# Adding a band term to attention biases: accumulating DMAs from GpSimd in place of VectorE adds

## The diff under test

DVE's eight adds of the mask to a bias are taken out. In their place POOL issues, for every head, a DMA that reads the mask from HBM and adds it to the bias buffer in SBUF, once the load of that bias has landed; its completion is counted by a semaphore for each of the three buffers. DVE's maximum of a head waits for that semaphore. The one-time load of the mask into SBUF and its tile are gone. The scores in pairs of heads, and the loads of the biases by ACT, are as before.

```diff
-        rstd1, mask = row_region()("rstd1", [P, LOC]), row_region()("mask", [P, LOC])
+        rstd1 = row_region()("rstd1", [P, LOC])
...
-        bias_masked, qk_done, max_done, exp_done = sem("bias_masked"), sem("qk_done"), sem("max_done"), sem("exp_done")
+        bias_masked = [sem(f"bias_masked{i}") for i in range(BIASES)]
+        qk_done, max_done, exp_done = sem("qk_done"), sem("max_done"), sem("exp_done")
...
             for u in range(UNITS):
                 if is_cut(u) and not lo_on_vector(u):
                     cut_lo(pool, nc.gpsimd, u, w_lo_pool)
+
+
+            for h in range(HEADS):
+                pool.wait_ge(bias_loaded[h % BIASES], 16 * (h // BIASES + 1))
+                nc.gpsimd.dma_start(bias_of(h), a["mask"], accum_op=ALU.add).then_inc(bias_masked[h % BIASES], 16)
...
-            act.dma_start(mask[:], a["mask"]).then_inc(mask_loaded, 16)
...
                     h = n - MEM_ITEMS
-                    dve.wait_ge(bias_masked, h + 1)
+                    dve.wait_ge(bias_masked[h % BIASES], 16 * (h // BIASES + 1))
...
-            def mask_bias(h):
-                if h == 0:
-                    dve.wait_ge(mask_loaded, 16)
-                dve.wait_ge(bias_loaded[h % BIASES], 16 * (h // BIASES + 1))
-                nc.vector.tensor_tensor(bias_of(h), bias_of(h), mask[:], ALU.add).then_inc(bias_masked, 1)
...
-            for h in range(BIASES):
-                mask_bias(h)
...
-                if BIASES < n <= HEADS:
-                    mask_bias(n - 1)
```

More of the change, by code:

```diff
@@ L440, in program @@
         row_sum_done, s_hi_done, s_lo_done = sem("row_sum_done"), sem("s_hi_done"), sem("s_lo_done")
-        mem_loaded, gates_loaded, mask_loaded, gains_loaded = (
-            sem("mem_loaded"), sem("gates_loaded"), sem("mask_loaded"), sem("gains_loaded"))
+        mem_loaded, gates_loaded, gains_loaded = sem("mem_loaded"), sem("gates_loaded"), sem("gains_loaded")
         bias_loaded = [sem(f"bias_loaded{i}") for i in range(BIASES)]
```

## The computation

```python
def chunked_attention(q, k, v, rel_bias, w_o):
    ...
    scores = jnp.einsum("bcqhd,bckhd->bhcqk", q, kb,
                        preferred_element_type=jnp.float32) * (ATT_HEAD_DIM ** -0.5)
    ...
    bias = rel_bias.astype(jnp.float32)[:, rel_idx]
    key_pos = jnp.arange(nc)[:, None] * CHUNK + jnp.arange(BAND)[None, :] - LEFT_CHUNKS * CHUNK
    valid = (key_pos >= 0)[None, None, :, None, :]
    scores = jnp.where(valid, scores + bias[None, :, None], MASK_VALUE)
    p = jax.nn.softmax(scores, axis=-1).astype(v.dtype)
```

## Baseline

| what | value |
|---|---|
| timed runs | 753.51 and 770.13 us, median 761.82 us |
| the profiled execution's own time | 753.82 us |
| its span on the slowest core | 752.0 us (all cores 749.1 to 752.0) |
| PE busy | 738.9 us, 98% of the span |
| DVE busy | 636.0 us, 85% |
| ACT busy | 401.3 us, 53% |
| POOL busy | 305.0 us, 41%, none of it after 436 us |
| attention heads | 574 to 609 us |

### One profiled run, no edit

How to read it: one execution, slowest core, us unless ns; L and a number is a source line. 1 busy time by engine, 2 the same in 40 slices (tenths; PEclk the granted TensorE clock), 3 DMA queues, 4 the chain that set the end, 5 groups by cost and what they waited for, 6 DMA issues and landing times. The chain is left out here.

```text
span 752.0 us, 11953 instructions; the slowest of 8 cores (749.1 to 752.0 us)
## 1 busy us (share of the span) xinstructions
PE 738.9 (98%) x4454; PEld 675.4 (90%) x4454; DVE 636.0 (85%) x881; ACT 401.3 (53%) x635; POOL 305.0 (41%) x212
## 2 busy tenths in 40 slices
PE   8999999999999999999999999999999999999996
PEld 6789999999999999999999998989888776778884
DVE  5999899998989898979797778889759889799986
ACT  4543464444443434353535345562267895788875
POOL 0167887878686868595859610000000000000000
PEclk9999999999999999999999999999999999999999
DMA  8348150504041413131322377695109999999992
GB/s 247 126 157 206 54 166 4 165 5 147 23 140 29 135 35 114 55 111 59 106 64 88 110 197 233 187 320 180 57 21 302 318 322 319 323 326 319 316 325 95
DMA packets 41842, 122.31 MB, mean 163 GB/s; under 512 B 3896, under 2 KB 4024, under 8 KB 41528
## 3 DMA queue, kind: packets, MB, share of 16 engines
q1 hardware_dynamic: 38448, 111.95, 47.0%
q10 hardware_dynamic: 3336, 9.59, 4.6%
HBM read 121.00 MB, written 3.15 MB: 165 GB/s over the span
## 5 line engine op out<-in xcount | busy, mean ns | idle before, releaser
L665 PE MATMUL ps<-s_hi,f_hi 128*128 128x320 f32 x560 | 173.1, 309 | 0.0
L667 PE MATMUL ps<-s_hi,f_lo 128*128 128x320 f32 x560 | 172.8, 309 | 0.0
L666 PE MATMUL ps<-s_lo,f_hi 128*128 128x320 f32 x560 | 172.8, 309 | 0.0
L566 POOL TENSOR_TENSOR f_lo<-w_raw,f_hi 128x512 fp32r<-128x512 f32 x84 | 123.4, 1483 | 18.8 <-ACT f_hi L1199 18.7
L665 PE MATMUL ps<-hid_hi,f_hi 128*128 128x320 f32 x352 | 109.6, 311 | 1.1 <-DVE x L1789 0.9
L666 PE MATMUL ps<-hid_lo,f_hi 128*128 128x320 f32 x352 | 108.7, 309 | 0.0
L667 PE MATMUL ps<-hid_hi,f_lo 128*128 128x320 f32 x352 | 108.7, 309 | 0.0
L665 PEld LDWEIGHTS ps<-s_hi,f_hi 128*128 128x128 f32 x560 | 105.1, 188 | 0.1
L666 PEld LDWEIGHTS ps<-s_lo,f_hi 128*128 128x128 f32 x560 | 105.1, 188 | 0.1
L667 PEld LDWEIGHTS ps<-s_hi,f_lo 128*128 128x128 f32 x560 | 105.1, 188 | 0.0
L1199 ACT ACTIVATE f_hi<-w_raw 128x512 fp32r<-128x512 f32 x84 | 52.7, 630 | 84.0 <-PE ps L667 84.0
(11 more groups left out here) (231 smaller groups left out, 1460.1 us busy)
## 6 DMA issues: line engine op xcount, KB each, us to landing
w_raw<-weights SPq DMA_DIRECT2D x152, 512.0 KB, 8.0
w_wide<-weights SPq DMA_DIRECT2D x54, 512.0 KB, 14.0
x<-x_in SPq DMA_DIRECT2D x8, 320.0 KB, 9.0
bias_rows<-rel_ext ACTq DMA_DIRECT2D x1, 2560.0 KB
bias<-bias_rows ACTq DMA_DIRECT2D x8, 320.0 KB, 7.6
gates<-b_gate ACTq DMA_DIRECT2D x1, 1536.0 KB, 11.6
w_raw<-weights SPq DMA_DIRECT2D x4, 256.0 KB, 8.3
mem_tok<-mem_in ACTq DMA_DIRECT2D x1, 1024.0 KB, 7.2
```

Of the source, the lines that this page charges most:

```text
L566: nc.gpsimd.tensor_tensor(f_lo[:, f_slot(p), :], whole_piece(p)[0], f_hi[:, f_slot(p), :].bitcast(F32), ALU.subtract).then_inc(f_lo_done, 1)
L665: nc.tensor.matmul(dst, sh, mh, start=start, stop=False)
L666: nc.tensor.matmul(dst, sh, ml, start=False, stop=False)
L667: return nc.tensor.matmul(dst, sl, mh, start=False, stop=stop)
```

## Timing with the edit

Change in run time: +1.2%.

The changed kernel takes 763.25 us (median of 11 runs) against 754.38 us for the kernel before (10 runs); the ratio is 1.0117, with a 95% interval of 1.0101 to 1.0133, so about 8.8 us slower. (The median of 761.82 us in the table of before was that of two runs, 753.51 and 770.13 us; the prediction counted from the faster.) The profiled execution took 763.66 us, spans 756.3 to 761.9 us. The second landing and the late head came as forecast and the time lies in the range, but the slowing is 8.8 us where 6.5 were forecast.

A forecast was written before the change was run, and what follows sets the result against it. The prediction took PE to bound the attention stage, with DVE busy 8.7 to 8.9 us in 10 and DMA engines full. From 753.5 us, 8 us of delays less 1.5 us of relief gave about 760 us, range 751.5 to 773.

The forecast's parts named there:

- The second landing: Attention stage: the accumulating DMA starts after the bias load lands, takes 10 to 11 us; some 19 us where 12.7 are there.
- the late head: Attention stage: head 3's maximum comes about 6 us late because its masked bias lands late.
- in 4 us: Opposite case: the accumulating DMA lands in about 4 us, nothing is late, 752 us; no chance of its own given.
- in twice a load's time: Slower case: the accumulating DMA takes twice a load, each round loses 12 us or more, toward 775 us.
- heads 4 and 5 follow: Attention stage: heads 4 and 5 are delayed with head 3, whose maximum is about 6 us late.
- head 6 pays again: Attention stage: head 6, whose buffer waits for head 3's maximum, loses about 6 us again.
- the first three biases cost nothing: Attention stage: the first three biases land early, so their accumulating DMAs cost nothing.
- the traffic hides in PE's stalls: Five late DMAs put 1.6 MB on full engines, 5 us, mostly inside PE's stalls.
- DVE's relief: Attention stage: eight adds, 6.6 us in all, leave DVE; a gain of about 1.5 us was counted.
- the sum: Whole kernel: 753.5 us, the faster timed run, plus 8 us less 1.5 us, about 760 us.
- two rounds: Attention stage: delays of about 6 us at head 3 and again at head 6, each costing PE about 4 us.
- 2.2 us of slack: Attention stage: PE's next scores stand 2.2 us behind head 3's maximum, so a 6 us delay costs about 4 us.

## Looking back

### Why the size of the slowing was missed, and its cause was not

**The main cause.** Each head's mask is now added by a DMA that can start only when the load of the head's bias has landed, and three buffers leave less time than the two landings take. On the slowest core the load of head 3's bias took 8.2 us, the accumulating DMA 10.4 us more, 18.9 us with the hand-over, where the kernel before had 12.7 us from the issue of the load to head 3's maximum (DVE's instruction that adds the bias to the scores and takes the row maximum); DVE waited 7.2 us, and 5.7 us again for head 6, whose buffer comes free with head 3's maximum. With five buffers and all eight accumulating DMAs kept, both waits and PE's stalls are gone: the stretch from the first scores to the first branch product is 42.1 us, against 43.5 us before the change and 50.7 to 54.3 us with it. The changed kernel takes 763.25 us against 754.38 us, a ratio of 1.0117.

**What the prediction had right.** That the accumulating DMA lands 10 to 11 us after its issue, and not in 4 us or in twice a load's time: it said 19 us for the two landings, and they were 18.9. That head 3 comes 6 us late: its maximum came 6.3 us later after head 0's than before. That heads 4 and 5 follow, and that head 6 pays again, if less. That the first three biases cost nothing: DVE waits for none of them. That the traffic hides in PE's stalls fits the runs: with the five DMAs put beside the old kernel, into spare SBUF buffers, the spans grew by 3.1 us, but in the changed kernel the work behind the heads takes no longer than before. And the worth of DVE's relief by itself: 1.5 us were said, 1.42 us were measured with the DMAs out of the way. Of these, 0.60 us is PE's wait for DVE ahead of one gate product, which is gone, and 0.5 us a wait ahead of the first branch product, 0.45 us in place of 0.97.

**The step that failed** is the sum: two rounds, each 6 us late less 2.2 us of slack ahead of PE's next scores, about 4 us, make 8 us; less 1.5 us of relief it is 6.5 us. By the trace of the slowest core it is 10.8 us in the stretch: 9.7 us of lateness with no slack taken off, 1.6 us for a lower clock that the sum had left out, less 0.5 us of relief.

- Lateness. Head 6's maximum is 9.7 us late and not 12: 6.3 us in the first round, 3.4 us in the second. From head 3's maximum to head 6's it is 18.74 us, where the kernel before took 15.34, and not 13.54 as from head 0's to head 3's: the second round had more time to lose, and the sum gave both the same.
- Slack. It was taken off twice, and there was none to take off. The 2.2 us ahead of the next scores did shorten PE's first stall, to 4.1 us. But a chain of DMAs runs on meanwhile, and decides when head 6's maximum is taken, whatever PE does before. What waits behind that is a product of the gate projections, whose bank DVE must first empty of the gates' logits, and PE had already waited 0.60 us for that in the kernel before. From head 6's maximum to this product it is 2.6 us in both kernels, so all 9.7 us went through.
- Relief. While the chain of the DMAs sets the pace, 6.6 us less work on DVE shorten nothing; only behind head 6's maximum 0.5 us remain.
- The clock, which the sum left out. After PE's second stall of 4.6 us the first nine products took 3.8 us; nine such products take 2.2 us elsewhere in the stretch. The granted clock is 0.57 in the mean of these 4 us, and product follows product after 0.43 us instead of 0.23: the lower level, 1.2 GHz. That is 1.6 us; less the 0.5 us of relief it makes the 1.05 us that the core loses behind head 6's maximum. The same dip follows the first stall and takes 1.6 us there too, but it costs nothing: the load of head 6's bias had gone out before it, and DVE still waited 5.7 us for that bias. The Trainium skill says in "TensorE: Matmul & The Clock Gate", section "Part 1: The HAM clock gate", that an idle TensorE stands at 1.2 GHz. The trace agrees only in part: the 6 us that hold the second hole still read 1.00, and 0.57 comes in the 4 us behind it; the measurement decides.

Two cores of the same execution are without the second dip, and they show both of the last terms by themselves. On cores 0 and 6 the landings for head 6 were shorter, PE stood 1.20 and 1.36 us and not 1.90 to 4.58, and the granted clock stayed at 1.00. On core 0, the end of this hole and 4 us behind it (us, PE, PEld, DVE, ACT, POOL, granted clock, DMA share, GB/s):

```profile
613.03 0.50 PE L670 MATMUL ps<-w_hi,h_hi 128*128 128x512 f32 x1 [1.20 <-DVE gates L1992]
614.00:618.00 4.00, 4.00 (x36) 3.21 (x35) 3.25 (x6) 3.77 (x7) 0.00 (x0) 1.00 1.03 407
```

From head 6's maximum to the first branch product these two cores take 11.47 us, 0.5 us less than the 11.98 us of the kernel before, which is the relief. Of the other six, five take 13.0 us, 1.55 us more than these two, and one takes 14.1 us. No run filled the stalls with products to take the dip away.

That 760 us came so near is in part luck. PE's two stalls, 4.11 and 4.58 us less the 0.60 us that it waited before, are 8.1 us, close to the 8 us of the sum. But the second is only what is left of the lateness at head 6 once the first stall and its dip, 4.1 and 1.6 us, have held PE up already. In the sum the lateness was taken too long, which in part made up for slack and relief that were not to be had and for the clock.

Over the eight cores the stretch grew by 7.1 to 10.8 us, 9.3 us in the mean, by how the landings fell. The work behind it took 0.5 us less than before, in the mean, and the first scores started 0.2 us later, so the mean span grew by 8.9 us; the measured time of the whole kernel grew by 8.8 us.

**The rivals.** That it is the adding which makes the DMA long: with a plain copy of the mask in its place, 7.5 of the 9.3 us remain. That it is the traffic: with five such DMAs beside the old kernel the stretch stayed at 43.54 us. That it is POOL's way of issuing: a plain copy from POOL took 8.9 us, and ACT's loads of the same size, just ahead of it, 7.9 to 8.9 us. That DVE's relief is worth more than the 1.5 us: with the mask added in HBM ahead of the attention, DVE without its adds and no DMA in the chain, the stretch was 42.1 us, the same 1.42 us less.

The Trainium skill, "DMA: Bandwidth & Descriptors", section "Anatomy of one DMA", puts a DMA from GpSimd at about 2.0 us and its bytes at 436 GB/s; for 320 KB that is an estimate of 2.75 us, with which the two landings would fit into the 12.7 us and nothing would be late. Here, on engines that are full with weights, the accumulating DMAs of heads 3 and 6 took 8.1 to 10.8 us from their issue on the eight cores, and the measurement decides.

### What to carry to other kernels

When work moves from an engine to a DMA, the question is not only whose time is saved, but how long the buffer's whole round becomes, from the issue of its load to its use, and how many buffers that round needs; take landing times from the trace of the same stretch, under the same load. A chain of DMAs that comes round again passes all its lateness on, so slack is taken off where the last of its products is waited for, and not once per round. Engine time saved beside such a chain is worth little until the chain is shorter than the round: here 0.5 of 1.42 us. And a stall can cost more than its length, when the products behind it run at the lower clock: here 1.6 us.

### What was not expected of the hardware

- Accumulating DMAs that nothing waits for cost far more with their destination in HBM than in SBUF. Eight of them into HBM lengthened the spans of cores 0 to 3 from 749.2 to 773.2 us; in the trace some 10 us of that are lost ahead of the heads and 14 us from the first scores on, where the last five of them stand. Those five alone, into SBUF, cost 3.1 us. Between 600 and 640 us the DMA engines were full with the eight into HBM and moved 255 GB/s instead of 321. What in them takes the time was not looked into.
- Adding in a DMA costs some 1.5 us more than copying the same 320 KB (10.4 against 8.9 us from issue to landing, mean of head 3 over eight and six cores), and the issue holds POOL 0.86 us instead of 0.54.
- The length of a hole in PE's work did not by itself decide whether the clock fell behind it. Over the 4 us behind holes of 1.90 and 1.95 us in the changed kernel the granted clock was 0.57; behind holes of 2.13 and 2.43 us, with a plain copy of the mask in place of the add, it was 1.00.
